# w_query loaded one head at a time, one head in the split-weight buffers, and the first 18 gathers in six slots

**Trace summary.** One profiled execution on the slowest core, in us unless ns is written; L12 is line 12 of the kernel. 1 busy time (PEld: TensorE's weight loads), 2 busy tenths in 40 slices (PEclk: granted clock), 3 DMA queues, 4 the chain that ended last, 5 costly groups with the idle time before them and its releaser, 6 DMA issues.

```text
span 2460.4 us, 25387 instructions
## 1 busy us (share of the span) xinstructions
PE 1869.5 (76%) x9197; PEld 1290.5 (52%) x9197; DVE 1605.4 (65%) x2021; ACT 610.1 (25%) x875; POOL 952.2 (39%) x761
## 2 busy tenths in 40 slices
PE   7999999999999998996875556665555445665654
PEld 6999888889889888985542222222222112122221
DVE  4544454555545545448677888779888887688775
ACT  5433554555545544321010000100010010010000
POOL 0000211111111111025566665655756666567563
PEclk9999999999999999998987777777877678987687
DMA  6666776776777766759999999999999999999997
GB/s 179 172 172 165 209 220 191 229 218 196 211 209 199 227 203 182 202 183 405 393 415 422 422 421 422 422 421 422 395 422 422 421 422 421 421 417 409 422 422 308
DMA packets 424231, 777.20 MB, mean 316 GB/s; under 512 B 14040, under 2 KB 344144, under 8 KB 355464
## 3 DMA queue, kind: packets, MB, share of 16 engines
q0 software_dynamic: 89168, 597.86, 59.4%
q1 hardware_dynamic: 333792, 175.71, 26.2%
q10 hardware_dynamic: 1168, 2.18, 0.2%
HBM read 754.51 MB, written 21.25 MB: 315 GB/s over the span
## 4 chain that ended last, share of the span: by engine, by line
DMA 30%; PE 18%; POOL 6%; DVE 5%; issue 2%; another core or an unknown queue 0%; ACT 0%; ACTq 0%; POOLq 0%; DVEq 0%
DMA ring<-in_expert_v,idx_all 28%; PE bank L1657 10%; POOL ring L657 6%; PE bank L1634 2%; PE bank L1489 1%; PE bank L1490 1%; DVE ring L1305 1%; PE bank L1491 1%; DVE x_tok L1323 1%; DMA ring<-in_expert_u,idx_all 1%; DMA ring<-in_expert_v,idx_s 1%; PE bank L1614 0%; DVE key_u L1234 0%; DVE val L1231 0%
## 5 line engine op out<-in xcount | busy, mean ns | idle before, releaser
L1657 PE MATMUL bank<-ring,diag 128*128 128x512 f32 x1000 | 677.7, 841 | 486.6 <-DMA ring<-in_expert_v,idx_all 425.1
L1305 DVE CUSTOM_DVE_ANT_0 ring<-ring,xn_tok 128x2048 f32<-128x2048 f32 x256 | 583.6, 2290 | 236.7 <-DMA ring<-in_expert_u,idx_all 229.5
L1657 PEld LDWEIGHTS bank<-ring,diag 128*128 128x128 f32 x1000 | 261.6, 274 | 895.5 <-issue 824.6
L1489 PE MATMUL bank<-act_hi,w_hi 128*128 128x264 f32 x2320 | 674.2, 291 | 17.5 <-DVE act_lo L1191 8.0
L1490 PE MATMUL bank<-act_lo,w_hi 128*128 128x264 f32 x2320 | 661.0, 285 | 0.0
L1491 PE MATMUL bank<-act_hi,w_lo 128*128 128x264 f32 x2320 | 660.1, 285 | 0.0
L998 DVE TENSOR_TENSOR w_lo<-raw,w_hi 128x2048 fp32r<-128x2048 f32 x145 | 332.7, 2294 | 422.0 <-ACT w_hi L685 421.7
L657 POOL DMA_INDIRECT ring<-in_expert_u,idx_all x256 | 434.0, 1695 | 309.0 <-DVE g_all L1299 134.2
L657 POOL DMA_INDIRECT ring<-in_expert_v,idx_all x256 | 378.8, 1480 | 296.6 <-PE bank L1657 232.0
L1489 PEld LDWEIGHTS bank<-act_hi,w_hi 128*128 128x128 f32 x2320 | 440.4, 190 | 74.5 <-issue 62.8
L1490 PEld LDWEIGHTS bank<-act_lo,w_hi 128*128 128x128 f32 x2320 | 441.1, 190 | 0.0
(11 more groups left out here) (231 smaller groups left out, 1211.1 us busy)
## 6 DMA issues: line engine op xcount, KB each, us to landing
raw<-in_w_in SPq DMA_DIRECT2D x129, 1024.0 KB, 6.4
s_ring<-in_state_gla POOLq DMA_DIRECT2D x64, 256.0 KB, 5.4
out<-s_ring POOLq DMA_DIRECT2D x64, 256.0 KB, 5.5
raw<-in_w_out SPq DMA_DIRECT2D x16, 1024.0 KB, 6.0
raw<-in_w_query SPq DMA_DIRECT2D x9, 1024.0 KB, 28.7
v_row<-v_samples POOLq DMA_DIRECT2D x32, 256.0 KB, 5.1
xslot<-in_w_query SPq DMA_DIRECT2D x7, 1024.0 KB, 11.8
ring<-in_expert_u,idx_all POOLq DMA_INDIRECT x256, 14.5
```

What stands on the lines that cost most here:

```text
L1305: v.tensor_tensor_reduce(ring[k][:], ring[k][:], xn_tok[:, b // PH, :], 1.0, 0.0, ALU.mult, ALU.add, w_all[:, b * TOPK + s:b * TOPK + s + ...
L1489: mm(out, hi_, act_hi[:, k, :], start=(k == 0), stop=False)
L1657: ins = mm(bank[sum_bank(t) + j][:], diag[nth % N_DIAG][:], ring[k][:, j * 512:(j + 1) * 512], start=first, stop=final)
```

**Timings so far.**

| what | value |
|---|---|
| time, median of 3 | 2466.62 us |
| profiled execution | 2461.95 us, span 2460.4 us |
| TensorE busy | 1869.5 us (76%) |
| VectorE busy | 1605.4 us (65%) |
| ScalarE busy | 610.1 us (25%) |
| GpSimd busy | 952.2 us (39%) |
| DMA | 777.20 MB, of it 597.86 MB in the gathers' queue |
| chain that ended last | DMA 30%, PE 18%, POOL 6%, DVE 5% of the span |

**Reference program.**

```python
q = (ht @ w_query).reshape(T, PEER_HEADS, 2, DQ_HALF)       # 8 heads, 2 halves of 128 columns
s1, s2 = (einsum of each half of q with its 128 sub_keys)
v1, i1 = top_k(s1, 16); v2, i2 = top_k(s2, 16)
top, pos = top_k(all sums v1 + v2, 16)                      # 16 of 16384 experts per token and head
g = softmax(top)
a = einsum('thkd,td->thk', expert_u[idx], ht)               # rows of 2048 floats, gathered
out = einsum('thk,thkd->td', g * gelu(a), expert_v[idx])
```

**Modification.** A head's 256 columns of w_query come in one transfer instead of two. Head 4 is loaded into the split-weight buffers w_hi, so the first 18 gathers turn in six slots, without those two; the two are first used after head 4's queries. After that eight slots turn as before. Row tile 0, which overwrites head 0's buffer, is made after the experts of head 0 are picked. Q_SLOTS and its helpers go.

```diff
@@ -240,10 +240,12 @@
         diag_s = [sb(f"diag_s{s}", [P, TS]) for s in range(PH)]
 
         RING = 8
-        ring_at = [at_act + s * size([P, D]) for s in range(4)] + [at_w + s * size([P, D]) for s in range(4)]
+        ring_at = [at_act + s * size([P, D]) for s in range(4)] + [at_w + s * size([P, D]) for s in (2, 3, 0, 1)]
         ring = [sb_at(f"ring{s}", [P, D], F32, at) for s, at in enumerate(ring_at)]
         g_row = sb("g_row", [P, D])
-        xslot = [sb_at(f"xslot{s}", [P, KT, P], F32, at_qk + s * size([P, D])) for s in range(3)]
+        two = 2 * size([P, D])
+        wq_at = (at_qk, at_raw + two, at_raw, at_qk + size([P, D]), at_w, at_raw + two, at_raw, at_qk + size([P, D]))
+        wq = [sb_at(f"wq{h}", [P, KT, 2 * P], F32, at) for h, at in enumerate(wq_at)]
 
         xs_rep = sb_at("xs_rep", [P, D], F32, at_h2T)
         gf_row = sb_at("gf_row", [P, D], F32, at_h2T + size([P, D]))
@@ -284,13 +286,19 @@
 
         diag_free = [done_at[n][1] for n, (kind, _, _, who) in enumerate(order_of) if kind == V_ and who == "pe"]
 
+        FEW = 6
+        slot_of = [n % FEW if n < 3 * FEW else (n - 3 * FEW) % RING for n in range(len(order_of))]
+        before = [max((z for z in range(max(n - 2 * RING, 0), n) if slot_of[z] == slot_of[n]), default=None)
+                  for n in range(len(order_of))]
+        nth_in_slot = [slot_of[:n].count(slot_of[n]) for n in range(len(order_of))]
+
         def ring_slot(kind, g, s):
 
-            return turn_of[kind, g, s] % RING
+            return slot_of[turn_of[kind, g, s]]
 
         def landed(kind, g, s):
 
-            return 16 * (turn_of[kind, g, s] // RING + 1)
+            return 16 * (nth_in_slot[turn_of[kind, g, s]] + 1)
 
         def eaten(kind, g, s):
 
@@ -375,7 +383,7 @@
         pe_used = sem("pe_used")
         dve_used = sem("dve_used")
         q_s_ready = sem("q_s_ready")
-        xslot_in = [sem(f"xslot_in{s}") for s in range(3)]
+        wq_in = [sem(f"wq_in{h}") for h in range(PH)]
         h2_turned = sem("h2_turned")
         h2T_ready = sem("h2T_ready")
         sc_mm = sem("sc_mm")
@@ -422,27 +430,6 @@
 
             return 16 * raw_slot(n0)[1] + i * (16 * (L // 4))
 
-        Q_SLOTS = ("x0", "x1", "x2", "r1", "r2", "r3", "r0", "x1", "x2", "r1", "r2", "r3", "r0", "x1", "x2", "r1")
-        Q_NTH = [Q_SLOTS[:j].count(Q_SLOTS[j]) for j in range(2 * PH)]
-        Q_LAST = [max((z for z in range(j) if Q_SLOTS[z] == Q_SLOTS[j]), default=None) for j in range(2 * PH)]
-
-        def last_raw(s):
-
-            return B_QRY - 1 - (B_QRY - 1 - s) % 4
-
-        def q_buf(j):
-
-            s = int(Q_SLOTS[j][1])
-            return raw[s] if Q_SLOTS[j][0] == "r" else xslot[s]
-
-        def q_landed(j):
-
-            s = int(Q_SLOTS[j][1])
-            if Q_SLOTS[j][0] == "r":
-                return raw_in[s], 16 * (last_raw(s) // 4 + Q_NTH[j] + 2)
-            return xslot_in[s], 16 * (Q_NTH[j] + 1)
-
-
         @block.sync
         def _(sp):
             for counter in from_one:
@@ -498,13 +485,24 @@
             sp.wait_ge(x2_in, 32)
             sp.dma_start(g_row[:], norm2_g.partition_broadcast(P).rearrange("p o d -> p (o d)")).then_inc(row_in, 16)
             sp.wait_ge(al_done, 2 * KT)
-            for j in range(2 * PH):
-                s = int(Q_SLOTS[j][1])
-                if Q_LAST[j] is not None:
-                    sp.wait_ge(mm_done, B_QRY + Q_LAST[j] + 1)
-                elif Q_SLOTS[j][0] == "r":
-                    sp.wait_ge(lo_done, last_raw(s) + 1)
-                sp.dma_start(q_buf(j)[:], wqry[:, :, j * P:(j + 1) * P]).then_inc(q_landed(j)[0], 16)
+            sp.wait_ge(mm_done, B_OUT + 1)
+
+            def load_query(h):
+
+                sp.dma_start(wq[h][:], wqry[:, :, 2 * h * P:2 * (h + 1) * P]).then_inc(wq_in[h], 16)
+
+            load_query(0)
+            sp.wait_ge(lo_done, B_QRY - 1)
+            load_query(1)
+            sp.wait_ge(lo_done, B_QRY)
+            load_query(2)
+            sp.wait_ge(mm_done, B_QRY)
+            load_query(4)
+            sp.wait_ge(mm_done, B_QRY + 2)
+            load_query(3)
+            for h in (5, 6, 7):
+                sp.wait_ge(mm_done, B_QRY + 2 * (h - 4) + 2)
+                load_query(h)
 
             sp.wait_ge(mm_done, B_END)
             sp.dma_start(gf_row[:], norm_f_g.partition_broadcast(P)).then_inc(row_in, 16)
@@ -641,8 +639,11 @@
 
             def free_slot(n):
 
-                if n >= RING:
-                    who, count = done_at[n - RING]
+                if before[n] is None:
+                    if slot_of[n] >= FEW:
+                        pool.wait_ge(mm_done, B_QRY + 10)
+                else:
+                    who, count = done_at[before[n]]
                     if who == "dot":
                         pool.wait_ge(u_used, count)
                     elif who == "dve":
@@ -654,8 +655,8 @@
 
                 n = turn_of[kind, g_, s]
                 free_slot(n)
-                g.indirect_dma_start(ring[n % RING][:], None, table,
-                                     bass.IndirectOffsetOnAxis(ap=idx, axis=0)).then_inc(ring_in[n % RING], 16)
+                g.indirect_dma_start(ring[slot_of[n]][:], None, table,
+                                     bass.IndirectOffsetOnAxis(ap=idx, axis=0)).then_inc(ring_in[slot_of[n]], 16)
 
             for b in range(N_BLK + 1):
                 if b < N_BLK:
@@ -1398,11 +1399,11 @@
 
             v.tensor_copy(pick_j[0:TS], ident[0:TS, 0:TS].unsqueeze(1).broadcast_to([TS, PH, TS])).then_inc(pick_ready, 1)
             dve.wait_ge(row_in, 16)
-            dve.wait_ge(mm_done, B_QRY + 1)
-            row_tile(0)
             keys_of(0)
             pairs_of(0)
             experts_of(0)
+            dve.wait_ge(mm_done, B_QRY + 2)
+            row_tile(0)
             dve.wait_ge(h2_ready, 1)
             for b in range(N_BLK + 1):
                 for s in range(TOPK):
@@ -1624,14 +1625,13 @@
 
                 j = n0 - B_QRY
                 if 0 in ks:
-                    landed_, count = q_landed(j)
-                    pe.wait_ge(landed_, count)
+                    pe.wait_ge(wq_in[j // 2], 16)
                     pe.wait_ge(acc_read, ONE + n0 - 1)
-                out, w = bank[ACC + n0 % 2][:, 0:T], q_buf(j)
+                out, w, cols_ = bank[ACC + n0 % 2][:, 0:T], wq[j // 2], slice(j % 2 * P, (j % 2 + 1) * P)
                 for k in ks:
                     if j == 0:
                         pe.wait_ge(h2T_ready, k + 1)
-                    ins = mm(out, w[:, k, :], h2T[:, k, :], start=(k == 0), stop=(k == KT - 1))
+                    ins = mm(out, w[:, k, cols_], h2T[:, k, :], start=(k == 0), stop=(k == KT - 1))
                 if KT - 1 in ks:
                     ins.then_inc(mm_done, 1)
 
```

**Effect.** Change in run time: -0.27%.

The changed kernel takes 2460.49 us (median of nine runs, 2459.11 to 2461.47), against 2466.61 us for the kernel before, run beside it: 6.1 us less, a ratio of 0.9973 with a 95% interval of 0.9965 to 0.9982.

The account below looks back on a forecast made before the run. From the first gather the kernel was taken to be bound by full DMA engines at 419 GB/s. Late w_query loads falling from 27 to 19 us save 8, less 2 for six slots: 6 us, giving 2460.5 us, range 2454 to 2468.

Parts of the forecast that it names:

- The price of the pieces: w_query transfers after the first gather: seven 512-byte-piece blocks take 27 us, six 1 KB-piece blocks 19 us, saving 8 us.
- TensorE's wait is not a gain of its own: Among the first V rows: TensorE's 9.85 us wait for w_query should go, but with full engines is not added.
- Six slots give back 2 us: Fourth V row's gather waits for TensorE's first V row; engines lack up to 5 us of work, 2 us taken.
- The start of the gathers stays: At the first gather, 1088 us: start unchanged, as the row tile behind the experts is done before the first rows land.

**Why the prediction was right in its time, and where its terms were off.**

**The cause.** From the first gather on the DMA engines are full, and the change takes DMA work out of that stage: fewer bytes of the query weights w_query, in pieces of 1 KB instead of 512 bytes. In the 212 us after the first gather SyncE's queue took 31.6 us of the engines before and 21.2 us after, 10.4 us less; 3.6 us were given back at the start of the gathers, and at the end of the stretch the gathers stood 2.39 MB further, 5.7 us at 419 GB/s. Measured: 6.1 us (2466.61 to 2460.49 us).

**The price of the pieces: right, a little low.** The prediction put seven 1 MB blocks of 512-byte pieces (a block is half a head, 128 columns) at 272 GB/s, 27 us, and six of 1 KB pieces, with no row to go by, half way between 23 and 15 us, at 19 us. The stage from which 272 was read also moved one row in larger pieces (1.05 of its 8.61 MB); the figure held even so. Shown: with each head in two 128-column transfers again, and its late queries made one block of V rows later so that no wait for w_query was left, the kernel took 2465.44 us, 5 us more; the engines carried 267 to 280 GB/s in such halves and 339 GB/s in whole heads, so six blocks take 22.5 to 23.6 us and 18.5 us. Smaller pieces and twice the transfers are not told apart there. With two more blocks loaded after the first gather, and eight slots, the kernel took 2466.63 us, 6.1 us more; two blocks at 339 GB/s are 6.2 us. The number of blocks was off: before, 0.54 MB of the eighth block were still under way when the gathers began, so 7.88 MB went through, 29.4 us at 268 GB/s (6.24 MB in 20.8% of 112 us). The saving was 10.4 us by the queue's time, not 8. The Trainium skill, in "DMA: Bandwidth & Descriptors", section Specifications, gives 512 bytes as the smallest transfer for line rate. Here 512-byte pieces ran at 267 to 280, 1 KB pieces at 339 and 8 KB rows at 409 GB/s, so for these loads the measurement decides: 512 bytes is not yet the full rate.

**TensorE's wait is not a gain of its own: right.** The prediction did not add the 9.85 us wait for w_query, as the engines were full in it. Shown twice: loads in halves, with no wait for them, still cost 5 us, and leaving out the loads of heads 5 to 7, for which nothing waited, still gained 5.1 us (2455.4 us). With the late queries moved back by a block in the kernel before, the wait among the first V rows went, another of 11.83 us came up later, and the time was 2466.99 us. Such a wait can leave the engines dry: with halves and the queries where they were, they fell to 0.69 for 10 us after a wait of 9.45 us. What that costs is not shown: the profiled execution took 2468.6 us, but the median was 2465.82 us, against 2465.44 us with the wait gone.

**Six slots give back 2 us: this term failed.** With two more blocks after the first gather the kernel took 2466.63 us with eight slots and 2466.3 us with six, so the slots cost nothing that could be measured. The changed kernel itself, with two blocks fewer, was not run with eight slots; its engines are at a share of 1.03 from 10 to 100 us after the first gather. Gathers are sent out later with six (the 24th came 70.0 us after the first, against 58.8 us with eight), but transfers of w_query are under way in the meantime, and the engines were full either way.

**The start of the gathers stays: this step failed.** The prediction held that the row tile, moved behind the experts of head 0, costs nothing, since it is done before the first rows land. It was done (at 1094.1 us, the first dot product came at 1099.9 us), but it runs beside the first gather's issue. Timelines of the changed kernel, GpSimd then VectorE:

```profile
1092.12 2.87 POOL L658 DMA_INDIRECT ring<-in_expert_u,idx_all  x1 [134.80 <-DVE g_all L1300]
1095.30 0.95 POOL L658 DMA_INDIRECT ring<-in_expert_u,idx_all  x1 [0.31 <-issue]
```

```profile
1091.75 2.35 DVE L1336 SCALAR_TENSOR_TENSOR xn_tok<-x_tok,rstd,g_row 128x2048 f32<-128x2048 f32 x1
1099.89 2.29 DVE L1306 CUSTOM_DVE_ANT_0 ring<-ring,xn_tok 128x2048 f32<-128x2048 f32 x1 [5.80 <-DMA ring<-in_expert_u,idx_all]
```

And GpSimd and VectorE in the kernel before, where VectorE was idle until its first dot product:

```profile
1087.98 1.03 POOL L657 DMA_INDIRECT ring<-in_expert_u,idx_all  x1 [134.18 <-DVE g_all L1299]
1089.32 0.95 POOL L657 DMA_INDIRECT ring<-in_expert_u,idx_all  x1 [0.31 <-issue]
```

```profile
1093.94 2.29 DVE L1305 CUSTOM_DVE_ANT_0 ring<-ring,xn_tok 128x2048 f32<-128x2048 f32 x1 [6.25 <-DMA ring<-in_expert_u,idx_all]
```

The first gather's instruction takes 2.87 us instead of 1.03, and the next six start 1.8 us later against the first. It took 2.87 us in every kernel with the row tile there, and 1.03 us in the two with it ahead. It starts while the row tile runs and ends 0.89 us after it; the other gathers of the two traces that start during such a row operation end 0.80 to 0.83 us after it. The Trainium skill, in "GPSIMD Engine Reference", section Key points, says that GpSimd shares its SBUF interfaces with VectorE and contends with VectorE instructions that have two SBUF inputs. The row tile has two, and the trace agrees, 2.87 against 1.03 us. Besides, the engines were empty while that instruction ran, where before the rest of the eighth block, 0.54 MB, was moving. Together it is the 3.6 us lost in the first 10 us. Ahead of the experts the row tile had cost nothing: there VectorE has to wait for the scores, and it now idles 2.46 us at that place. That the row tile has a price is read from the traces; the changed kernel with it put elsewhere was not run.

**Why the sum held.** A saving larger than forecast by 2.4 us (10.4 for 8) met a loss at the start of 3.6 us in place of the 2 us for the slots. The mechanism, less DMA work in a stage with full engines, was right; the agreement to 0.1 us was luck.

**What to carry to other kernels.**

Where DMA engines are full to the end, count what goes through them there, in bytes and by the size of the pieces; a wait of a compute engine in such a stretch was here that same time seen twice. Look whether the engines run dry behind it. The price of a transfer holds at the margin only: leaving out all six late blocks gained 5.1 us, not their 18.5 us, as some 8.5 us of them had run in gaps that the gathers leave where VectorE or a slot holds them up. So find the gaps before moving more loads out, and let no long VectorE operation be under way when the first gather is issued (2.87 instead of 1.03 us here; not tried).

**What the runs showed of the hardware.**

- Loads in pieces of 1 KB and transfers of 2 MB, instead of 512 bytes and 1 MB, ran at 339 GB/s instead of 267 to 280 beside running gathers; the gathers' rows of 8 KB had 409 GB/s.
- With w_query in 512-byte pieces the engines had a share of 1.04 at 395 GB/s over 90 us, and with fewer loads in 1 KB pieces 1.03 at 409: a share of busy time does not tell how much is moved.
- A gather's instruction on GpSimd took 0.94 to 1.03 us with no VectorE row operation of 2048 elements (2.3 us long) around. One that started during such an operation ended 0.80 to 0.89 us after that operation's end, up to 3.0 us in all (147 cases in the two traces up to some 1440 us). Where the row operation started second, the gather's instruction took 0.94 us in 41 of 43 cases.
